# Where matmul operands start within 128 bytes: weights moved 64 bytes off, data kept on a multiple

### What does this kernel compute?

```python
h = h + rglru_mixer(rmsnorm(h, g), ...)       # u = hn @ w_in; conv; gates; scan; @ w_out
h = h + swiglu(rmsnorm(h, g), w_gu, w_down)   # (silu(g) * v) @ w_down
shared = shared_kv(h, ...)                    # hn @ kv_w, compressed blocks
h = h + nsa_mixer(rmsnorm(h, g), w_q, ...)    # u = hn @ w_q; three branches; @ w_o
h = h + swiglu(rmsnorm(h, g), w_gu, w_down)
x = rmsnorm(h, final_g)
proj = x @ w_in                               # second block
merged = g_a * (o_a @ w_branch_a) + g_b * (o_b @ w_branch_b)
x = layer_norm(ALPHA * x + merged @ w_out)
x = layer_norm(ALPHA * x + square(relu(x @ w_ff1)) @ w_ff2)
```

### Which lines change?

Pads are added between the buffers of a partition. One of 64 bytes ahead of `whi`/`wlo` puts them 64 bytes past a multiple of 128; one behind them puts what follows back where it was. The others move `xc`, `ch` and what follows them, and `mh` and `ml`, from 64 bytes past to a multiple, and `ahead_hi`/`ahead_lo` stay 64 past. No instruction is added, removed or reordered.

```diff
+STEP64 = 16
...
         raw = [sb(f"raw{i}", [P, UNIT], F32) for i in range(N_RAW)]
+
+        sb("w_pad", [P, STEP64], F32)
         whi = [sb(f"whi{i}", [P, UNIT], F32R) for i in range(N_SPLIT)]
         wlo = [sb(f"wlo{i}", [P, UNIT], F32R) for i in range(N_SPLIT)]
+        sb("x_pad", [P, STEP64], F32)
         xres = sb("xres", [P, NT, D], F32)
         xth = sb("xth", [P, KD, S], F32R)
         xtl = sb("xtl", [P, KD, S], F32R)
...
         cc = sb("cc", [P, 4, NR], F32, ph)
-        sb("mixer_pad", [P, 8], F32, ph)
+        sb("mixer_pad", [P, 8 + STEP64], F32, ph)
         xc = sb("xc", [P, NR, S], F32, ph)
         ch = sb("ch", [P, NR, S], F32R, ph)
         cl = sb("cl", [P, NR, S], F32R, ph)
...
         p2.close()
+        sb("m_pad", [P, STEP64], F32, ph)
         mh = sb("mh", [P, KD, S], F32R, ph)
         ml = sb("ml", [P, KD, S], F32R, ph)
 
+        sb("ahead_pad", [P, STEP64], F32, ph)
         ahead_hi = sb("ahead_hi", [P, UNIT], F32R, ph)
         ahead_lo = sb("ahead_lo", [P, UNIT], F32R, ph)
```

### Where does the old version spend its time?

How to read it: one execution, slowest core, us unless ns; L and a number is a source line. 1 busy time by engine, 2 the same in 40 slices (tenths; PEclk the granted TensorE clock), 3 DMA queues, 4 the chain that set the end, 5 groups by cost and what they waited for, 6 DMA issues and landing times.

```text
span 1130.2 us, 15598 instructions
## 1 busy us (share of the span) xinstructions
PE 1086.7 (96%) x6326; PEld 948.3 (84%) x6326; DVE 708.4 (63%) x935; ACT 574.3 (51%) x819; POOL 32.3 (3%) x46
## 2 busy tenths in 40 slices
PE   6999899999999899998999999999999998999997
PEld 5998688888888899776888888898799878899996
DVE  6877764544558765775565455475667586555556
ACT  5899563443456454654544354454455343444441
POOL 1100010000000000000100000000000100000000
PEclk9999999999999899999999999999999999999999
DMA  6654556556544665001484654654343454655541
GB/s 208 203 160 156 161 182 224 178 161 220 186 149 150 170 222 192 1 1 39 140 285 162 221 184 160 216 175 160 117 145 113 166 193 142 210 192 182 193 139 37
DMA packets 128502, 183.50 MB, mean 162 GB/s; under 512 B 7680, under 2 KB 104128, under 8 KB 128304
## 3 DMA queue, kind: packets, MB, share of 16 engines
q1 hardware_dynamic: 126912, 178.08, 48.5%
q0 software_dynamic: 1232, 4.08, 1.3%
q10 hardware_dynamic: 288, 0.36, 0.1%
HBM read 181.45 MB, written 1.05 MB: 161 GB/s over the span
## 4 chain that ended last, share of the span: by engine, by line
PE 84%; DVE 6%; ACT 6%; issue 2%; DMA 0%; POOL 0%; DVEq 0%; ACTq 0%
PE bank L597 80%; PE bank L600 4%; ACT whi L1347 2%; ACT L1334 2%; DVE wlo L1877 1%; DVE xres L1883 1%; ACT work L1334 1%; DVE xc L1883 1%; DVE bn L2664 0%; ACT ii L1334 0%; ACT rr L1334 0%; DMA xres<-in_x 0%; DVE xtl L1877 0%; DVE ob L1877 0%; ACT xc L1334 0%
## 5 line engine op out<-in xcount | busy, mean ns | idle before, releaser
L1877 DVE TENSOR_TENSOR wlo<-raw,whi 128x2048 fp32r<-128x2048 f32 (+2 forms) x173 | 389.6, 2257 | 169.7 <-ACT whi L1347 168.1
L1347 ACT CAST whi<-raw 128x2048 fp32r<-128x2048 f32 (+4 forms) x172 | 323.2, 1885 | 93.2 <-PE bank L597 93.2
L597 PE MATMUL bank<-whi,xth 128*128 128x512 f32 (+2 forms) x528 | 206.8, 395 | 5.6 <-DVE xtl L1877 5.6
L597 PE MATMUL bank<-wlo,xth 128*128 128x512 f32 (+2 forms) x528 | 202.0, 386 | 0.0
L597 PE MATMUL bank<-xth,whi 128*128 128x256 f32 x640 | 183.0, 288 | 4.9 <-DVE wlo L1877 2.8
L597 PE MATMUL bank<-xtl,whi 128*128 128x256 f32 x640 | 180.9, 285 | 0.0
L597 PE MATMUL bank<-xth,wlo 128*128 128x256 f32 x640 | 179.2, 284 | 0.0
L597 PE MATMUL bank<-whi,xtl 128*128 128x512 f32 (+2 forms) x528 | 143.6, 386 | 0.0
L597 PEld LDWEIGHTS bank<-xth,whi 128*128 128x128 f32 x640 | 122.9, 193 | 8.1 <-DVE wlo L1877 3.4
L597 PEld LDWEIGHTS bank<-xtl,whi 128*128 128x128 f32 x640 | 122.9, 193 | 0.6
L597 PEld LDWEIGHTS bank<-whi,xth 128*128 128x128 f32 x528 | 99.5, 189 | 27.8 <-issue 8.7
(11 more groups left out here) (273 smaller groups left out, 1542.8 us busy)
## 6 DMA issues: line engine op xcount, KB each, us to landing
raw<-in_ffn_w_gu SPq DMA_DIRECT2D x88, 512.0 KB, 5.0
raw<-in_w_ff SPq DMA_DIRECT2D x32, 1024.0 KB, 5.4
raw<-in_ffn_w_down SPq DMA_DIRECT2D x22, 1024.0 KB, 4.9
raw<-in_w_in SPq DMA_DIRECT2D x20, 1024.0 KB, 5.1
raw<-in_a_w_in SPq DMA_DIRECT2D x12, 1024.0 KB, 6.7
raw<-in_b_w_q SPq DMA_DIRECT2D x8, 792.0 KB, 5.8
raw<-in_a_w_out SPq DMA_DIRECT2D x6, 1024.0 KB, 4.9
raw<-in_kv_w SPq DMA_DIRECT2D x6, 1024.0 KB, 5.2
```

The source lines that it names most:

```text
L597: return pe.matmul(out_, lhs, rhs, start=start, stop=stop, skip_group_check=True)
L1347: act.copy(hi_of(u)[0:np_, 0:n], raw[u % N_RAW][0:np_, 0:n]).then_inc(sig["rounded"], 1)
L1877: return dve.tensor_tensor(out_, x, y, op)
```

### How long did it take before?

| what | value |
|---|---|
| time, median of 3 runs | 1133.37 us |
| time of the profiled execution | 1131.98 us |
| its span | 1130.2 us |
| TensorE busy (PE) | 1086.7 us, 96% |
| weight load of TensorE (PEld, overlaps PE) | 948.3 us, 84% |
| VectorE busy (DVE) | 708.4 us, 63% |
| ScalarE busy (ACT) | 574.3 us, 51% |
| DMA | 162 GB/s mean |
| granted TensorE clock | 0.991 of full speed |
| chain that ended last | PE 84%, DVE 6%, ACT 6%, issue 2% |
| 0 to 110 us: busy PE, DVE, ACT | 96.81, 83.96, 93.22 us |
| matmuls 128 x 256, `xth` or `xtl` over `whi` or `wlo` | 3 x 640 |
| matmuls 128 x 512, `whi` or `wlo` over `xth` or `xtl` | 3 x 496 |
| matmuls 128 x 512, `whi` or `wlo` over `hth` or `htl` | 3 x 176 |
| matmuls 128 x 256, `hth` or `htl` over `whi` or `wlo` | 3 x 32 |

### Faster or slower?

New time over old: 1.0073, so slower.

The kernel with the change takes 1141.51 us (median of 9 runs, 1137.40 to 1145.26); the kernel before took 1132.88 us in 9 runs beside it (1129.69 to 1136.58). The ratio is 1.0073, 95% interval 1.0055 to 1.0090: slower by about 8.6 us, where 7 us less was forecast.

The account below looks back on a forecast made before the run. TensorE was taken to bound the kernel. 14.4 us less at 256 columns and 6.0 us more at 512 gave 8.4 us less; 1 us off for waiting gave 1126 us, range 1120 to 1131.

Parts of the forecast that it names:

- That TensorE sets the time, and that only its steps move: Whole kernel: TensorE is busy 96% of the span and 84% of the chain of waits; the change moves no work.
- That the 256-column matmuls would gain 7 ns each, 14.4 us in all: 2,064 matmuls with `xth`, `hth` or `whi` moving go from alike to 64 bytes apart: 7 ns each, 14.4 us less.
- That the 512-column matmuls would lose 3 ns each, 6.0 us in all: Feed-forward and slab projections: 2,016 matmuls go from alike to 64 bytes apart, 3 ns each, 6.0 us more.
- That `ch`, `mh` and the ahead pair, already 64 apart, would stay as they were: Matmuls with `ch`, `mh`, `ahead_hi`/`ahead_lo`: pairings stay 64 bytes apart, so no change in time.
- That the 288 matmuls of `x2h` and `bkh` would become alike, at under 1 us: `x2h` and `bkh` already lie 64 bytes off, so their 288 matmuls become alike: worth under 1 us.
- That some of the gain would be lost to waiting for split weights in the first 110 us: First 110 us, ScalarE busy 93 us, VectorE 84: part of the 4 us due may become waiting; 1 us taken off.
- The strongest way to slower: 7 ns belongs to the few buffers seen, 512-column matmuls still lose 3 ns each: about 1139 us; slower given 0.03.

### Why was the prediction wrong?

**The main cause of the measured outcome.** The change made the 512-column matmuls slower by 5 to 6 ns each where it moved them from alike to 64 bytes apart, and by 4 to 5 ns where they had been 64 apart already; the 256-column ones got only 2 ns faster. In the two traces the 512-column steps cost 11.6 us more (6.06 + 3.34 + 2.08 + 0.16) and the 256-column steps 4.1 us less. What decides is the distance, the start of the still operand less that of the moving one modulo 256 bytes, with its sign, and not how far apart they are modulo 128. Putting the weights back on a multiple of 128 with every distance kept left the loss as it was (1140.61 us). Turning the sign of the distances between weights and data with every place modulo 128 kept took the kernel to 1127.43 us, under the 1133 of before. Bringing only the data buffers `hth`, `htl`, `mh` and `ml` back to the weights' place brought the 512-column steps over them from 233 ns down to between 227 and 228, and the time down to 1137.53 us. At 512 columns the two signs differ in all but one of the long series of matmuls. At 256 columns the sign moves how many series run at 113 ns and how many at 118; what picks one for a given series is not shown.

**That TensorE sets the time, and that only its steps move:** right. The sum of the step differences, 7.27 us, is the growth of the span, 7.1 us, but for rounding and the ends; the split of the weights took as long as before (2256 ns against 2257, 1876 against 1885).

**That the 256-column matmuls would gain 7 ns each, 14.4 us in all:** this is the step that failed. The 7 ns was read from one pair, the weight buffer `ahead_hi` moving over `xth`, where the still operand started 64 bytes ahead of the moving one modulo 256. The change put `xth` and the weights 64 bytes apart too, but with the still operand 64 behind. There the mean step is 117.7 ns, not 113: the gain was 2.1 ns a matmul, 3.6 us for the 1,920 with `xth`. With the sign turned, the mean step did fall to 114.7 ns. A rule had been taken from pairs that lay on one side, and used for the other side.

**That the 512-column matmuls would lose 3 ns each, 6.0 us in all:** right in its direction, but sized from the wrong side in the same way. The 3 ns came from `mh`, whose start lay 64 behind that of the moving weights; the change put the data 64 ahead. The loss was 5.3 ns over `xth` and 6.2 over `hth`, 9.4 us in all.

**That `ch`, `mh` and the ahead pair, already 64 apart, would stay as they were:** wrong, and the clearest sign in the trace. Their sign turned, and the mean step over `mh` rose from 228.9 to 233.4 ns (2.1 us in all), that of `ch` moving from 114.8 to 117.8 ns, and the ahead pair's from 114.2 to 117.8 ns.

**That the 288 matmuls of `x2h` and `bkh` would become alike, at under 1 us:** not so for most of them. Rows of 396 weights (1584 bytes) and `bkh` slices of 60 elements (240 bytes) are no multiples of 64 bytes, so the distance differs from slice to slice. In the two traces these groups got 0.3 and 0.9 us shorter; the second holds waits, and changed by another 1.4 us in the run that kept every distance, so nothing is shown of it.

**That some of the gain would be lost to waiting for split weights in the first 110 us:** the change did not put it to the test, for the gain did not come (117.7 ns a step there for 118.6). With the sign turned it did come: 113.4 ns a step, which is 3.9 us over the 744 matmuls of this stretch, but the stretch got only 0.8 us shorter and the waits took the rest. So the reason was right, and the 1 us taken off for it too small: about 3 us.

**The strongest way to slower,** that the 7 ns belongs to the few buffers seen while the 512-column matmuls lose 3 ns each: it ended near the right time (1139 us) by luck in part. The 7 ns did not carry over to the other buffers, but it was not a property of the few buffers seen, since `ch` and `ahead_hi` lost it themselves; and the loss at 512 columns was about twice its size.

The Trainium skill, "TensorE: Matmul & The Clock Gate", section "Back-to-back issue gap", gives an isolated matmul a gap of N/2.4 + 2.5 ns at full clock, which is 109 ns at 256 columns and 216 ns at 512. No series of these kinds runs there: 113 ns and 226 to 227 ns a step are the shortest averages that the series here hold. What the placing of the operands moved lies above that, up to 120 and 233 ns.

### What carries over to other kernels?

Where TensorE is the limit and weight loads run beside matmuls, the place in memory of the two operands was worth some per cent of a step in this kernel: 120 to 113 ns at 256 columns, 233 to 227 ns at 512, and 14 us of 1141 by 128 bytes of pad. Before such a rule is taken from pairs that a trace already holds, write down the sign and the full distance of each pair and which operand moves, and see whether the planned layout lands on a pair that was measured; and look for pairs that the change should leave alone, since they show first that the rule is wrong.

Of the distances run, the best was not the same for the two shapes (0 for 512 columns, +64 for 256), and a buffer that plays both roles, like `xth`, can't have both. And where TensorE waits for its operands as soon as it gets faster, a shorter step comes out as a wait: with the sign turned, 3.9 us of shorter steps in the first 110 us left 0.8 us.

### What did the runs show of the hardware that was not expected?

- At 512 columns the cost depends on the distance (start of the still operand less that of the moving one) modulo 256 bytes, as far as these runs go. Counted modulo 512, distances of +64 (`xth` in the change) and of -192 (`mh` in the change) both took 233 ns, and -64 (`mh` with the sign turned) and +192 (`xth` there) both took 229 ns; a distance of 0 took 227 to 228. A distance of 128 was not run.
- At 256 columns the same two operands at the same distance run a whole series at 118 ns or a whole series at 113 ns: 21 steps in 2.47 us and 30 steps in 3.40 us in one execution, with the sign turned. The distance changes how often each comes (2% of the `xth` steps at 115 ns or less at -64, 71% at +64; at distance 0 nearly all take 120), but it does not decide alone: in the kernel with the change, `ahead_hi` moving over `xth` at -64 took 118 ns in both of its series, and with the sign turned, at the same distance, 118 in one and 113 in the other. What picks the one or the other at the start of a series stays open, as does why the relative start of the two operands matters at all: the records show when a matmul starts, not what its reads wait for.
